# Dilated attention on one core: which operand of the value matmul is loaded and which one streams

## The chip, the core and the metric

The kernel is a whole decoder block in one launch on one core of a Trainium2 chip. The metric is device microseconds of the launch, the median of a few runs. TensorE multiplies: it loads one operand into its array as weights and streams the other through it, and writes to PSUM. VectorE and ScalarE copy from PSUM to SBUF and do the element-wise work, GpSimd and SyncE issue DMAs here.

## The reference

Only the attention branch matters here. For each of three dilation patterns a query at position *s* attends to keys of the same residue class in its own block of 128 (sub-sampled) positions and in the block before.

```python
DILATION_PATTERNS = ((128, 1), (512, 4), (2048, 16))   # 8 heads of 64, SEQ 2048
...
    s = jnp.einsum('bnqrhd,bnkrhd->bnrhqk', qb, kc) * head_dim ** -0.5 + bias
    s = jnp.where(mask, s, NEG_INF)
    m = jnp.max(s, axis=-1, keepdims=True)
    p = jnp.exp(s - m)
    l = jnp.sum(p, axis=-1)
    o = jnp.einsum('bnrhqk,bnkrhd->bnqrhd', p, vc) / jnp.transpose(l, (0, 1, 4, 2, 3))[..., None]
```

The division by `l` and the softmax over the three patterns are done later, in the stage that merges the branches. What attention stores for every pattern is the undivided `p @ v`, the maximum and the sum, for each token and head.

## The kernel before

`program` runs its stages one after the other, with a barrier between them: modulation, projection, state-space branch, attention (`stage_attention`), merge, routing, experts, output. All data are float32.

Attention works in 48 **units** of 128 queries: units 0 to 15 are dilation 1, 16 to 31 dilation 4, 32 to 47 dilation 16. A unit has four **steps**, each for a pair of heads, so there are 192 steps `m`. `has_prev` says whether a unit has a block of keys before its own: units 1 to 15 and twelve of units 16 to 31 have one (27 units, 108 steps), the others (21 units, 84 steps) have not, and their steps are half as large in the keys. There is no scheduler; each engine runs the list that the code writes, and semaphores tie them. For a step TensorE does these groups:

- **S** (`scores`, L1078): two matmuls, one head in the upper and one in the lower 64 rows of the array. With dilation 4 and 16 the queries and keys are read with a stride.
- **T** (`turn`, L1088): four transposes (two without a block before) of the probabilities, so that the keys lie on partitions.
- **V** (`values`, L1103): four matmuls (two without). The weights are 128 keys x 64 columns of `v`, the stream is the 128 columns of the turned probabilities, and the output is turned: 64 head channels on partitions, 128 queries along the row. Two heads of a pair go to the two halves of the array's columns. The profile records each such float32 matmul as two instructions, a transpose as one.
- **Q** (`turn_qk`, L1059): four transposes of the next unit's queries or keys, in steps 0 and 1 of units 0 to 14.
- **O** (`turn_o`, L1067): four transposes at the end of each unit that turn the finished output of the unit before back.

In a step, TensorE's list is S of step m+2, Q if there is one, T of step m, V of step m-1, and O in the last step of a unit. T, Q and O all go through a single PSUM tile each: Q and O share `ps_qk`, so that a Q waits until VectorE has emptied the O ahead of it, and the reverse.

VectorE adds the bias and takes the maximum (`bias_max`, L1144 to L1147), copies queries and keys out (`evac_qk`, L1130) and copies the finished output from `ps_qk` to `osb` (`evac_o`, L1153). ScalarE does the exponentials (L1183), copies the turned probabilities out (L1195) and copies the turned output from `ps_o` to `oT` (`evac_oT`, L1174). GpSimd stores `osb`.

Of the kernel before, what the change touches and what calls it, by code (L numbers as in the profile page):

```python
# [8 lines left out]
ACT = mybir.ActivationFunctionType  # L9
# [5 lines left out]
P = 128  # L15
# [947 lines left out]
def stage_attention(nc, g, A, S):  # L963
# [5 lines left out]
    with Ctx(nc) as c:  # L969
# [3 lines left out]
        pT = [c.sb(f"probsT{b}", [P, 2, 2, P]) for b in range(2)]  # L973
        nm = [c.sb(f"negmax{b}", [P, 2]) for b in range(4)]
        osb = [c.sb(f"osb{b}", [P, AW + 2 * NH]) for b in range(4)]
        oT = [c.sb(f"oT{b}", [P, NP_, P]) for b in range(2)]
        tick = c.sb("tick", [P, 4])
        ps_t = c.ps("ps_qk", [P, NP_, P])
        ps_s = [c.ps(f"ps_s{b}", [P, 2 * P]) for b in range(4)]
        ps_p = [c.ps(f"ps_p{b}", [P, 2, 2, P]) for b in range(2)]  # L980
        ps_o = c.ps("ps_o", [P, NP_, P])
        t_ps, t_ev = c.sem("turned_psum"), c.sem("turned_out")
        ot_d = c.sem("oT_done")
        mx = c.sem("max_done")
        s_ps, s_sb = c.sem("s_psum"), c.sem("s_biased")
        ex = c.sem("exp_done")
# [4 lines left out]
        order = ["q0", "k0"]  # L991
        for u in range(NU):
            order += [f"q{u + 1}", f"k{u + 1}"] if u + 1 < NT else []
            order += [f"o{u - 1}"] if u else []
        order += [f"o{NU - 1}"]

        def turned(name):

            return order.index(name) + 1
# [33 lines left out]
        with nc.Block() as block:  # L1033
# [10 lines left out]
            @block.gpsimd  # L1044
            def _(pool):
                for u in range(NU):
                    pool.wait_ge(t_ev, turned(f"o{u}"))
                    pool.dma_start(step_tokens(S["o"][u // NT], u, 0, AW + 2 * NH), osb[u % 4][:, :]).then_inc(o_st[u % 4], 16)
                for b in range(4):
                    pool.wait_ge(o_st[b], 16 * NU // 4)  # L1050

            @block.tensor
            def _(pe):
                def turn_qk(u, h):
                    pe.wait_ge(qk_in[u % 2], 16 * (u // 2 + 1))
                    if turned("qk"[h] + str(u)) > 1:
                        pe.wait_ge(t_ev, turned("qk"[h] + str(u)) - 1)
                    for n in range(NP_):
                        mm = nc.tensor.transpose(ps_t[:, n, :], qk[u % 2][:, (NP_ * h + n) * P:(NP_ * h + n + 1) * P],  # L1059
                                                 g["ident"][:, :])  # L1060
                    mm.then_inc(t_ps, 1)

                def turn_o(u):
                    pe.wait_ge(ot_d, u + 1)
                    pe.wait_ge(t_ev, turned(f"o{u}") - 1)
                    for n in range(NP_):
                        mm = nc.tensor.transpose(ps_t[:, n, :], oT[u % 2][:, n, :], g["ident"][:, :])  # L1067
                    mm.then_inc(t_ps, 1)

                def scores(m):  # L1070
                    u, j = m // NP_, m % NP_
                    if u <= NT and j == 0:
                        pe.wait_ge(t_ev, turned(f"k{min(u, NT - 1)}"))
                    if m > 1:
                        pe.wait_ge(s_sb, m - 1)
                    for h in range(2):
                        lo, hi = HD * h, HD * h + HD
                        mm = nc.tensor.matmul(slot(m, h)[:, (0 if has_prev(u) else P):], queries(u, lo, hi, j),  # L1078
                                              keys(u, lo, hi, j), start=True, stop=True)
                    mm.then_inc(s_ps, 1)  # L1080

                def turn(m):
                    pe.wait_ge(ex, m + 1)
                    if m > 1:
                        pe.wait_ge(p_sb, m - 1)
                    for h in range(2):
                        for w in range(0 if has_prev(m // NP_) else 1, 2):
                            mm = nc.tensor.transpose(ps_p[m % 2][:, h, w, :], pr[m % 4][:, h, w * P:(w + 1) * P],  # L1088
                                                     g["ident"][:, :])
                    mm.then_inc(p_ps, 1)  # L1090

                def values(m):
                    u, j = m // NP_, m % NP_
                    if j == 0:
                        pe.wait_ge(v_in[u % 4], 16 * (u // 4 + 1))
                        if u:
                            pe.wait_ge(ot_d, u)
                    pe.wait_ge(p_sb, m + 1)
                    has = has_prev(u)
                    for w in range(0 if has else 1, 2):  # L1100
                        for h in range(2):
                            hh = head(j, h)
                            mm = nc.tensor.matmul(ps_o[HD * h:HD * h + HD, j, :], vv[(u - 1 + w) % 4][:, hh * HD:(hh + 1) * HD],  # L1103
                                                  pT[m % 2][:, h, w, :], start=not (has and w), stop=w == 1)
                    mm.then_inc(pv, 1)

                turn_qk(0, 0)
                turn_qk(0, 1)
                scores(0)
                scores(1)  # L1110
                for m in range(NP_ * NU):
                    u, j = m // NP_, m % NP_
                    if m + 2 < NP_ * NU:
                        scores(m + 2)
                    if j < 2 and u + 1 < NT:
                        turn_qk(u + 1, j)
                    turn(m)
                    if m:
                        values(m - 1)
                    if j == 3 and u:  # L1120
                        turn_o(u - 1)
                values(NP_ * NU - 1)
                turn_o(NU - 1)

            @block.vector
            def _(v):
                def evac_qk(u, h):
                    v.wait_ge(t_ps, turned("qk"[h] + str(u)))
                    dst = (qT, kT)[h][:, :, P * u:P * u + P]
                    v.tensor_copy(dst, ps_t[:, :, :]).then_inc(t_ev, 1)  # L1130

                def bias_max(m):
                    u, j, b = m // NP_, m % NP_, m % 4
                    p, r = u // NT, u % 4
                    k0 = 0 if has_prev(u) else P
                    if j == 0 and u >= 4:
                        v.wait_ge(o_st[r], 16 * (u // 4))
                    if m > 3:
                        v.wait_ge(p_ps, m - 3)
                    v.wait_ge(s_ps, m + 1)  # L1140
                    v.memset(tick[:, b:b + 1], 0.0)
                    for h in range(2):
                        hh = head(j, h)
                        v.tensor_tensor_reduce(pr[b][:, h, k0:], slot(m, h)[:, k0:], g["bias"][:, p, hh, k0:], 1.0, -3e38,  # L1144
                                               ALU.add, ALU.max, osb[r][:, AW + hh:AW + hh + 1]).then_inc(mx, 1)
                    v.wait_ge(mx, 2 * m + 2)
                    v.tensor_scalar(nm[b][:, :], osb[r][:, AW + head(j, 0):AW + head(j, 1) + 1], -1.0, None,  # L1147
                                    ALU.mult).then_inc(s_sb, 1)

                def evac_o(u):  # L1150
                    v.wait_ge(t_ps, turned(f"o{u}"))
                    v.wait_ge(ex, NP_ * u + NP_)
                    v.tensor_copy(osb[u % 4][:, 0:AW], ps_t[:, :, :].rearrange("p h d -> p (h d)")).then_inc(t_ev, 1)  # L1153

                v.wait_ge(g["bias_in"], 16 * len(DILS))
                evac_qk(0, 0)
                evac_qk(0, 1)
                for m in range(NP_ * NU):
                    u, j = m // NP_, m % NP_
                    bias_max(m)  # L1160
                    if j == 0 and u > 1:
                        evac_o(u - 2)
                    if j in (1, 2) and u + 1 < NT:
                        evac_qk(u + 1, j - 1)
                evac_o(NU - 2)
                evac_o(NU - 1)

            @block.scalar
            def _(act):
                def evac_oT(u):  # L1170
                    act.wait_ge(pv, NP_ * u + NP_)
                    if u > 1:
                        act.wait_ge(t_ps, turned(f"o{u - 2}"))
                    nc.scalar.activation(oT[u % 2][:, :, :], ps_o[:, :, :], ACT.Copy).then_inc(ot_d, 1)  # L1174

                for m in range(NP_ * NU + 1):
                    u, j = m // NP_, m % NP_
                    if m < NP_ * NU:
# [5 lines left out]
                                                     bias=nm[m % 4][:, h:h + 1],  # L1184
                                                     accum_out=osb[u % 4][:, AW + NH + hh:AW + NH + hh + 1])
                        e.then_inc(ex, 1)
                    if j == 1 and u:
                        evac_oT(u - 1)
                    if m:
                        q = m - 1  # L1190
                        act.wait_ge(p_ps, m)
# [1 line left out]
                            act.wait_ge(pv, q - 1)  # L1193
                        w0 = 0 if has_prev(q // NP_) else 1
                        nc.scalar.activation(pT[q % 2][:, :, w0:, :], ps_p[q % 2][:, :, w0:, :], ACT.Copy).then_inc(p_sb, 1)  # L1195
                evac_oT(NU - 1)


def stage_ssm(nc, g, A, S):
# [1275 lines left out]
```

## Time and profile before

| | us |
|---|---|
| median of three runs (3465.98 to 3471.45) | 3469.02 |
| the profiled execution, its own time | 3473.07 |
| its span, first to last instruction | 3471.2 |
| TensorE busy | 2940.7 (85%) |
| VectorE busy | 1779.6 (51%) |
| ScalarE busy | 1245.9 (36%) |
| V, the value matmuls: first to last start in the span | 1122.7 to 1545.5 |

The profiled execution is 1.9 us longer than its span, and 4.05 us above the median. Attention is about an eighth of the span. Busy time of TensorE in the table is the time in which at least one of its matmul instructions runs, by a model of their ends; it does not tell how densely the array is fed. The granted clock of TensorE is given as a share of full speed: 1.00 is 2.4 GHz and 0.50 is 1.2 GHz, and there is nothing between.

### The profile page before, as it was taken

To read this page: it belongs to the slowest core of one execution; us is meant where nothing else is said; L and a number is where in the kernel's file an instruction comes from. 1 tells how busy PE (TensorE), PEld (TensorE's weight loads), DVE (VectorE), ACT (ScalarE), POOL (GpSimd) and SP (SyncE) were. 2 spreads that over 40 slices of the span, in tenths; PEclk is the share of its full clock that TensorE was granted. 3 is DMA by queue.
4 is the path that set the end of the run, shared out by engine and by line. 5 is a ranking of instruction groups with operands and counts; after the bars stand their busy time and mean duration, and the time that the engine had idled before them with its cause. 6 is when DMAs were issued, how large, how long until landed. Compare 5 with 4: busy or idle time off the path is not lost. (4 is left out here: it accounts for less than half of the span.)

```text
span 3471.2 us, 43892 instructions
## 1 busy us (share of the span) xinstructions
PE 2940.7 (85%) x13682; PEld 2158.2 (62%) x13683; DVE 1779.6 (51%) x3552; ACT 1245.9 (36%) x2161; POOL 354.3 (10%) x477
## 2 busy tenths in 40 slices
PE   5788998999967999987989989579899999898840
PEld 2267787887856665554555555457777777776630
DVE  6643634343124654435555555455655565657656
ACT  0221102111112766641222222244645455455633
POOL 5401101111000000000000000010001010000024
PEclk8899999999988999758999999679999999999975
DMA  7772423212167321115233222356855556668768
GB/s 210 266 249 81 149 73 127 85 67 85 61 240 256 117 75 57 63 60 190 86 103 110 85 92 97 145 182 221 311 199 178 197 184 235 218 240 310 294 230 290
DMA packets 234059, 565.54 MB, mean 163 GB/s; under 512 B 38307, under 2 KB 73139, under 8 KB 227292
## 3 DMA queue, kind: packets, MB, share of 16 engines
q1 hardware_dynamic: 202972, 466.19, 38.8%
q0 software_dynamic: 19168, 65.43, 5.3%
q10 hardware_dynamic: 11808, 32.51, 2.4%
q8 instruction: 60, 0.98, 0.1%
q14 instruction: 51, 0.42, 0.0%
HBM read 438.85 MB, written 142.52 MB: 167 GB/s over the span
## 5 line engine op out<-in xcount | busy, mean ns | idle before, releaser
L857 PE MATMUL pso<-w_in_hi,h_hi 128*128 128x512 f32 x1024 | 411.3, 402 | 25.2 <-issue 12.5
L857 PE MATMUL pso<-w_in_lo,h_hi 128*128 128x512 f32 x1024 | 406.3, 397 | 0.0
L857 PE MATMUL pso<-w_in_hi,h_lo 128*128 128x512 f32 x1024 | 403.3, 394 | 0.0
L1799 DVE TENSOR_TENSOR w_lo<-w_lo,w_hi (+1 forms) x132 | 293.2, 2282 | 0.0
L1793 ACT ACTIVATE w_hi<-w_lo (+1 forms) x132 | 241.3, 1901 | 88.0 <-DMA w_lo<-in_w_dram 87.8
L857 PEld LDWEIGHTS pso<-w_in_hi,h_hi 128*128 128x128 f32 x1024 | 195.9, 191 | 68.2 <-issue 21.5
L2260 DVE TENSOR_TENSOR w_lo<-w_raw,w_hi 128x2048 fp32r<-128x2048 f32 x100 | 224.4, 2284 | 22.9 <-ACT w_hi L2218 22.9
L2174 PE MATMUL ps_g<-w_hi,xgT_hi 128*128 x400 | 179.8, 450 | 65.2 <-DVE w_lo L1799 54.0
L857 PEld LDWEIGHTS pso<-w_in_lo,h_hi 128*128 128x128 f32 x1024 | 195.2, 191 | 44.9
L857 PEld LDWEIGHTS pso<-w_in_hi,h_lo 128*128 128x128 f32 x1024 | 195.7, 191 | 42.6
L1183 ACT ACTIVATE probs<-probs,negmax 128x256 f32<-128x256 f32 (+1 forms) x384 | 173.2, 454 | 116.1 <-DVE negmax L1147 116.0
L2218 ACT ACTIVATE w_hi<-w_raw 128x2048 fp32r<-128x2048 f32 x100 | 185.5, 1907 | 0.0
L2174 PE MATMUL ps_g<-w_hi,xgT_lo 128*128 x400 | 174.0, 435 | 0.0
L2155 PE MATMUL ps_y<-w_hi,actT_hi 128*128 128x512 f32 x400 | 162.2, 406 | 13.0 <-DVE w_lo L2260 13.0
L2174 PE MATMUL ps_g<-w_lo,xgT_hi 128*128 x400 | 172.8, 432 | 0.0
L1078 PE MATMUL ps_s<-kT_all,qT_all 64*128 64x256 f32 (+1 forms) x768 | 171.3, 530 | 1.4 <-DVE kT_all L1130 1.0
L906 DVE TENSOR_SCALAR h_exact<-pst,acol,bcol 128x128 f32<-128x128 f32 x256 | 84.4, 401 | 155.7 <-PE pst L850 151.8
L2174 PE MATMUL ps_u<-w_hi,xgT_lo 128*128 x400 | 158.6, 396 | 0.0
L2174 PE MATMUL ps_u<-w_hi,xgT_hi 128*128 x400 | 158.5, 396 | 0.0
L2174 PE MATMUL ps_u<-w_lo,xgT_hi 128*128 x400 | 158.5, 396 | 0.0
L2155 PE MATMUL ps_y<-w_lo,actT_hi 128*128 128x512 f32 x400 | 157.1, 393 | 0.0
L2155 PE MATMUL ps_y<-w_hi,actT_lo 128*128 128x512 f32 x400 | 156.6, 392 | 0.0
(372 smaller groups left out, 5367.4 us busy)
## 6 DMA issues: line engine op xcount, KB each, us to landing
w_lo<-in_w_dram SPq DMA_DIRECT2D x64, 2048.0 KB, 14.6
w_raw<-in_w_dram SPq DMA_DIRECT2D x32, 2048.0 KB, 8.9
s_yb<-yo ACTq DMA_DIRECT2D x50, 512.0 KB, 4.7
wmod<-in_w_mod_dram SPq DMA_DIRECT2D x48, 512.0 KB, 5.6
rec<-s_rec SPq DMA_DIRECT2D x32, 704.0 KB, 4.3
xt<-in_x_dram SPq DMA_DIRECT2D x32, 512.0 KB, 5.3
w_raw<-in_w_in_dram SPq DMA_DIRECT2D x32, 512.0 KB, 4.9
s_qkvu<-proj_st SPq DMA_DIRECT2D x16, 1024.0 KB, 4.7
```

The source lines that it names most:

```text
L857: mm = nc.tensor.matmul(pso[n][:, :], a[b][:, k, :], w[:, k, cols], start=k == 0 and m == 0, stop=k == KD - 1 and m == 2)
L906: v.tensor_scalar(h[:, k, :], pst[k // 4][:, k % 4, :], g["acol"][:, 0, k:k + 1], g["bcol"][:, 0, k:k + 1], ALU.mult, ALU.add).then_inc(ht, 1)
L1078: mm = nc.tensor.matmul(slot(m, h)[:, (0 if has_prev(u) else P):], queries(u, lo, hi, j), keys(u, lo, hi, j), start=True, stop=True)
L1183: e = nc.scalar.activation(pr[m % 4][:, h, k0:], pr[m % 4][:, h, k0:], ACT.Exp, bias=nm[m % 4][:, h:h + 1], accum_out=osb[u % 4][:, AW + N ...
L1793: nc.scalar.activation(w13_piece(E["hi13"], side, j), w13_piece(E["lo13"], side, j).bitcast(F32), ACT.Copy).then_inc(E["hi_d"], 1)
L1799: v.tensor_tensor(w13_piece(E["lo13"], side, j), w13_piece(E["lo13"], side, j).bitcast(F32), w13_piece(E["hi13"], side, j), ALU.subtract). ...
L2155: mm = nc.tensor.matmul(psY[:, h, :], a[:, k, :], w[:, k, 512 * h:512 * h + 512], start=k == 0 and q == 0, stop=k == KE - 1 and q == 2)
L2174: mm = nc.tensor.matmul(o[:, :], xp[:, k, :], wp[:, ds(side, 1), m, k, :].rearrange("p a n -> p (a n)"), start=k == 0 and q == 0, stop=k = ...
L2218: nc.scalar.activation(w2_piece(w2h, j), w2_piece(w2r, j), ACT.Copy).then_inc(w2h_d[j], 1)
L2260: v.tensor_tensor(w2_piece(w2l, j), w2_piece(w2r, j), w2_piece(w2h, j), ALU.subtract).then_inc(w2l_d[j], 1)
```

## The change

The operands of V change places. The turned probabilities (128 keys x 128 queries) become the weights and 64 columns of `v` stream, so that `ps_o` holds the output as it is stored: queries on partitions, all eight heads along the row. `ps_o` is copied straight to `osb` by VectorE. O, the tile `oT` and ScalarE's copy into it go away, and with them O's turns in the order of `ps_qk`. VectorE's copy of unit u-1 stands after the second `bias_max` of unit u; it was the copy of unit u-2 after the first one.

```diff
-        oT = [c.sb(f"oT{b}", [P, NP_, P]) for b in range(2)]
...
-        ps_o = c.ps("ps_o", [P, NP_, P])
+        ps_o = c.ps("ps_o", [P, NH, HD])
...
-            order += [f"o{u - 1}"] if u else []
-        order += [f"o{NU - 1}"]
...
-                def turn_o(u):
-                    pe.wait_ge(ot_d, u + 1)
-                    pe.wait_ge(t_ev, turned(f"o{u}") - 1)
-                    for n in range(NP_):
-                        mm = nc.tensor.transpose(ps_t[:, n, :], oT[u % 2][:, n, :], g["ident"][:, :])
...
                         if u:
-                            pe.wait_ge(ot_d, u)
+                            pe.wait_ge(o_ev, u)
                     pe.wait_ge(p_sb, m + 1)
                     has = has_prev(u)
-                    for w in range(0 if has else 1, 2):
-                        for h in range(2):
-                            hh = head(j, h)
-                            mm = nc.tensor.matmul(ps_o[HD * h:HD * h + HD, j, :], vv[(u - 1 + w) % 4][:, hh * HD:(hh + 1) * HD],
-                                                  pT[m % 2][:, h, w, :], start=not (has and w), stop=w == 1)
+                    for h in range(2):
+                        hh = head(j, h)
+                        for w in range(0 if has else 1, 2):
+                            mm = nc.tensor.matmul(ps_o[:, hh, :], pT[m % 2][:, h, w, :], vv[(u - 1 + w) % 4][:, hh * HD:(hh + 1) * HD],
+                                                  start=not (has and w), stop=w == 1)
...
-                    if j == 3 and u:
-                        turn_o(u - 1)
...
                 def evac_o(u):
-                    v.wait_ge(t_ps, turned(f"o{u}"))
+                    v.wait_ge(pv, NP_ * u + NP_)
                     v.wait_ge(ex, NP_ * u + NP_)
-                    v.tensor_copy(osb[u % 4][:, 0:AW], ps_t[:, :, :].rearrange("p h d -> p (h d)")).then_inc(t_ev, 1)
+                    v.tensor_copy(osb[u % 4][:, 0:AW], ps_o[:, :, :].rearrange("p h d -> p (h d)")).then_inc(o_ev, 1)
...
-                    if j == 0 and u > 1:
-                        evac_o(u - 2)
+                    if j == 1 and u:
+                        evac_o(u - 1)
...
-                def evac_oT(u):
-                    act.wait_ge(pv, NP_ * u + NP_)
-                    if u > 1:
-                        act.wait_ge(t_ps, turned(f"o{u - 2}"))
-                    nc.scalar.activation(oT[u % 2][:, :, :], ps_o[:, :, :], ACT.Copy).then_inc(ot_d, 1)
```

On TensorE, at the border between two units of dilation 1, this stands before (line, instruction, output and inputs, shape of the output, count):

```order
L1078 MATMUL ps_s<-kT_all,qT_all 128x256 x2
L1088 MATMUL ps_p<-ident,probs 128x128 x4
L1103 MATMUL ps_o<-probsT,v 64x128 x4
L1067 MATMUL ps_qk<-ident,oT 128x128 x4
L1078 MATMUL ps_s<-kT_all,qT_all 128x256 x2
L1059 MATMUL ps_qk<-ident,qk 128x128 x4
L1088 MATMUL ps_p<-ident,probs 128x128 x4
```

and this after, where the lines of the file are some tens lower:

```order
L1068 MATMUL ps_s<-kT_all,qT_all 128x256 x2
L1078 MATMUL ps_p<-ident,probs 128x128 x4
L1093 MATMUL ps_o<-v,probsT 128x64 x4
L1068 MATMUL ps_s<-kT_all,qT_all 128x256 x2
L1056 MATMUL ps_qk<-ident,qk 128x128 x4
L1078 MATMUL ps_p<-ident,probs 128x128 x4
```

S, Q and T stand as they stood. O is gone, and V writes 128 partitions x 64 where it wrote 64 x 128.

On VectorE, around the copy of the finished output in the first steps of a unit of dilation 1, before:

```order
L1147 TENSOR_SCALAR negmax<-osb 128x2
L1153 COPY osb<-ps_qk 128x512
L1141 MEMSET tick 128x1
L1144 ISA probs,osb<-ps_s,bias 128x256
L1144 ISA osb 128x1
L1144 ISA probs,osb<-ps_s,bias 128x256
L1144 ISA osb 128x1
L1147 TENSOR_SCALAR negmax<-osb 128x2
L1130 COPY qT_all<-ps_qk 128x4x128
```

and after:

```order
L1128 MEMSET tick 128x1
L1131 ISA probs,osb<-ps_s,bias 128x256
L1131 ISA osb 128x1
L1131 ISA probs,osb<-ps_s,bias 128x256
L1131 ISA osb 128x1
L1134 TENSOR_SCALAR negmax<-osb 128x2
L1140 COPY osb<-ps_o 128x512
L1117 COPY qT_all<-ps_qk 128x4x128
```

The copy to `osb` has moved behind the bias and maximum of the second step, right ahead of the copy of the queries, which stood there alone.

## Rows read from the trace of the kernel before

**Rows 1.** The page: its first line.
```profile
span 3471.2 us, 43892 instructions
```

**Rows 2.** Stretches of attention: length, busy time (count) by engine, granted clock, DMA.
```profile
1125.00:1200.00 75.00, 73.06 (x636) 48.63 (x634) 46.79 (x228) 54.92 (x178) 4.34 (x8) 1.00 0.36 115
...
1412.00:1436.00 24.00, 22.04 (x150) 13.64 (x149) 11.51 (x87) 17.46 (x75) 1.62 (x3) 1.00 0.27 84
1437.00:1546.00 109.00, 108.96 (x534) 61.76 (x532) 40.71 (x295) 59.59 (x250) 6.48 (x12) 0.50 0.17 55
```

**Rows 3.** TensorE's groups in order, dilation 1: start, length, line, count, [idle before].
```profile
1195.56 0.66 PE L1088 MATMUL ps_p<-ident,probs 128*128 128x128 f32 x4
1196.15 0.66 PE L1103 MATMUL ps_o<-probsT,v 128*64 128x128 f32 x8
1196.74 0.66 PE L1067 MATMUL ps_qk<-ident,oT 128*128 128x128 f32 x4
1197.32 0.70 PE L1078 MATMUL ps_s<-kT_all,qT_all 64*128 64x256 f32 x4
1198.27 0.63 PE L1059 MATMUL ps_qk<-ident,qk 128*128 128x128 f32 x4 [0.24 <-DVE osb L1153]
...
1199.85 0.70 PE L1078 MATMUL ps_s<-kT_all,qT_all 64*128 64x256 f32 x4
1200.48 0.65 PE L1059 MATMUL ps_qk<-ident,qk 128*128 128x128 f32 x4
...
1201.50 0.33 PE L1103 MATMUL ps_o<-probsT,v 128*64 128x128 f32 x2
```

**Rows 4.** TensorE in the stretch granted 0.50, dilation 16.
```profile
1491.74 1.12 PE L1067 MATMUL ps_qk<-ident,oT 128*128 128x128 f32 x4
1492.79 0.81 PE L1078 MATMUL ps_s<-kT_all,qT_all 64*128 64x128 f32 x4
1493.53 0.69 PE L1088 MATMUL ps_p<-ident,probs 128*128 128x128 f32 x2
1494.15 0.70 PE L1103 MATMUL ps_o<-probsT,v 128*64 128x128 f32 x4
1494.77 0.81 PE L1078 MATMUL ps_s<-kT_all,qT_all 64*128 64x128 f32 x4
```

**Rows 5.** TensorE in the state-space stage: transposes, then whole-array float32 matmuls.
```profile
1008.36 0.38 PE L1278 MATMUL psU<-ident,ug 128*128 128x128 f32 x2
1008.58 1.06 PE L1289 MATMUL psB<-uT,rec 128*128 128x128 f32 x8
1009.47 0.60 PE L1297 MATMUL psY<-rec,uT 128*128 128x256 f32 x2
```

**Rows 6.** TensorE in the merge stage: 128 columns of weights, 36 columns streamed.
```profile
1659.60 1.98 PE L1562 MATMUL psBS<-w_router,x2T 128*128 128x36 f32 x16 [0.74 <-ACT x2T L1642]
```

**Rows 7.** L1919 alone, 128 columns of weights, 64 streamed: busy PE, PEld, clock, DMA.
```profile
2248.00:2263.00 15.00, 13.89 (x64) 13.73 (x64) 0.50 0.35 137
```

**Rows 8.** TensorE in dilation 16 at full clock, one unit from V to V.
```profile
1419.79 0.44 PE L1103 MATMUL ps_o<-probsT,v 128*64 128x128 f32 x4 [0.40 <-ACT probsT L1195]
1420.15 0.80 PE L1078 MATMUL ps_s<-kT_all,qT_all 64*128 64x128 f32 x4
1420.88 0.44 PE L1088 MATMUL ps_p<-ident,probs 128*128 128x128 f32 x2
1421.25 0.44 PE L1103 MATMUL ps_o<-probsT,v 128*64 128x128 f32 x4
...
1426.91 0.44 PE L1103 MATMUL ps_o<-probsT,v 128*64 128x128 f32 x4 [0.40 <-ACT probsT L1195]
```

**Rows 9.** The end of O and its copy, dilation 1, from the timeline of all engines.
```profile
1134.52 0.70 PE L1078 MATMUL ps_s<-kT_all,qT_all 64*128 64x256 f32 x4
1134.62 0.69 DVE L1153 COPY osb<-ps_qk 128x512 f32<-128x512 f32 x1 [2.44 <-PE ps_qk L1067]
```

More of the change, by code:

```diff
@@ L980, in stage_attention @@
         ps_p = [c.ps(f"ps_p{b}", [P, 2, 2, P]) for b in range(2)]
-        ps_o = c.ps("ps_o", [P, NP_, P])
+        ps_o = c.ps("ps_o", [P, NH, HD])
         t_ps, t_ev = c.sem("turned_psum"), c.sem("turned_out")
-        ot_d = c.sem("oT_done")
+        o_ev = c.sem("o_out")
         mx = c.sem("max_done")
@@ L1046, in _ @@
                 for u in range(NU):
-                    pool.wait_ge(t_ev, turned(f"o{u}"))
+                    pool.wait_ge(o_ev, u + 1)
                     pool.dma_start(step_tokens(S["o"][u // NT], u, 0, AW + 2 * NH), osb[u % 4][:, :]).then_inc(o_st[u % 4], 16)
@@ L1060, in turn_qk @@
                                                  g["ident"][:, :])
-                    mm.then_inc(t_ps, 1)
-                def turn_o(u):
-                    pe.wait_ge(ot_d, u + 1)
-                    pe.wait_ge(t_ev, turned(f"o{u}") - 1)
-                    for n in range(NP_):
-                        mm = nc.tensor.transpose(ps_t[:, n, :], oT[u % 2][:, n, :], g["ident"][:, :])
                     mm.then_inc(t_ps, 1)
@@ L1119, in _ @@
                         values(m - 1)
-                    if j == 3 and u:
-                        turn_o(u - 1)
                 values(NP_ * NU - 1)
-                turn_o(NU - 1)
             @block.vector
@@ L1160, in _ @@
                     bias_max(m)
-                    if j == 0 and u > 1:
-                        evac_o(u - 2)
+                    if j == 1 and u:
+                        evac_o(u - 1)
                     if j in (1, 2) and u + 1 < NT:
                         evac_qk(u + 1, j - 1)
-                evac_o(NU - 2)
                 evac_o(NU - 1)
@@ L1186, in _ @@
                         e.then_inc(ex, 1)
-                    if j == 1 and u:
-                        evac_oT(u - 1)
                     if m:
@@ L1195, in _ @@
                         nc.scalar.activation(pT[q % 2][:, :, w0:, :], ps_p[q % 2][:, :, w0:, :], ACT.Copy).then_inc(p_sb, 1)
-                evac_oT(NU - 1)
 def stage_ssm(nc, g, A, S):
```

## The prediction

> **What bounds the kernel now.** The page gives the span [rows 1]; attention lies in it between barriers, so what is gained or lost in attention reaches the end one for one, and only its own profile matters. I read the stretches of that stage first [rows 2]. TensorE is busy 73.06 of 75 us in dilation 1 and 108.96 of 109 us in the last part, VectorE and ScalarE far less. Busy time alone would not prove a bound, since the ends of matmuls are modelled, so I then read TensorE's groups one by one, from start to start [rows 3, 4]. They follow each other without a gap at the same distances in every unit; the only idle time of dilation 1 is 0.24 us before Q, released by VectorE's copy of the turned output. So attention costs the sum of TensorE's groups, plus a few named waits. The third thing to see is the granted clock [rows 2]: 1.00 up to 1436 us, 24 us into dilation 16, and 0.50 from 1437 us to the end.
>
> **The price of a group.** At full clock in dilation 1 [rows 3]: T 0.59 us (1195.56 to 1196.15), V 0.59, O 0.58, S 0.63 (1199.85 to 1200.48). Q and T, eight transposes, together take 1.02 (1200.48 to 1201.50). Four more transposes thus cost 0.43, or 0.108 each, and a group of four has 0.16 on top. This 0.16 is paid when the next group uses the array in another division: T uses all of it, V halves of its columns, S halves of its rows, while Q and T, which use it alike, pay once. At half clock [rows 4]: O 1.05, S 0.74, T of two transposes 0.62, V 0.62; so a transpose is (1.05 - 0.62)/2 = 0.215 and the surcharge 0.19.
>
> **Removed.** 48 O groups and ScalarE's copies to `oT`. ScalarE is not the bound, so its copies are worth nothing by themselves. An O is 0.58 at full clock, 1.05 at half.
>
> **V, the price that is unknown.** No V of the new form (128 columns of weights, 64 streamed) is in attention. The upper bound is a matmul instruction with both at 128 columns: eight in 0.89 us, 0.111 each [rows 5]. There two transposes ahead of them take 0.22 and no surcharge, so going from transposes to whole-array matmuls is free. The lower bound would be that the stream sets the price, half of 0.111, 0.055. Against it stands L1562: 128 columns of weights and only 36 streamed, and 16 of them still take 1.98 us, the tail of the last included, 0.12 each at most [rows 6]. With a stream of a quarter the price does not fall, so I take 0.111 at full clock. At half clock L1919 has exactly the new form, 64 in 13.89 us, 0.217 each [rows 7]. Today's V pays far less, since its two heads run side by side: eight in 0.59 with the surcharge.
>
> The Trainium skill states in TensorE: Matmul & The Clock Gate, section LDWEIGHTS (loading the stationary operand), that a weight load takes about its number of columns divided by 1.2, in ns, whatever the rows: 107 ns for 128 columns, 53 for 64. It speaks against this change, which doubles the columns loaded, and the 0.111 us of this case agrees; the row at half clock does not, 0.217 against 0.107. By the rule the 64 steps at half clock would cost 27 us less than by the row, and the sum below would come out at 3473; I go by the row.
>
> **T and V together.** With V on the whole array T and V form one group and one surcharge goes. A step with a block before, full clock: 0.16 + 4 x 0.108 + 8 x 0.111 = 1.48, against 0.59 + 0.59 = 1.18: +0.30. Without one: 0.16 + 0.22 + 0.44 = 0.82, against 0.37 + 0.36 = 0.73 [rows 8]: +0.09. Without one at half clock: 0.19 + 0.43 + 4 x 0.217 = 1.49, against 1.24: +0.25. If the surcharge stays after all, 128 x 0.16 + 64 x 0.19 = 33 us come on top.
>
> **The moved copy.** VectorE's copy of the output follows the last V of a unit now, and the copy of the queries is queued behind it. The Q of the keys in step 1 waits for both. Today the copy starts 0.10 us after the start of the S that hides it and takes 0.69 [rows 9], and the stretch from that S to Q is 0.95 instead of 0.63 [rows 3]: a wait of 0.32 for one copy. With a second copy of the same size in the chain the wait is 0.32 + 0.69 = 1.01. In units 1 to 14 this costs 14 x 0.69 = 9.7 us. Dilation 4 and 16 have no Q; what waits behind the copy there is the next `bias_max`, whose result TensorE needs a step later. The output's store and its buffer come no later than now.
>
> **The sum.** Dilation 1: 60 steps x 0.30 + 4 x 0.09 = 18.4, less 16 x 0.58 = 9.3 for O, plus 9.7 of wait: +18.8. Dilation 4: 48 x 0.30 + 16 x 0.09 = 15.8, less 9.3: +6.5. Dilation 16 hangs on the clock. A unit at full clock is 7.12 now [rows 8], of which 4 x 1.46 + 0.58 = 6.42 is groups and 0.70 waits; at half clock 4 x 1.98 + 1.05 = 8.97. Now that is 24 us at full clock (3.4 units) and 12.6 units of 8.97, 137 us in all. After, a unit is 4 x (0.73 + 0.82) = 6.2 plus 0 to 0.7 of waits, say 6.5, at full clock, and 4 x (0.74 + 1.49) = 8.92 at half.
>
> The clock is the part that no row prices in advance. Before it fell, TensorE ran half-size groups with S in strides, O once a unit, and 0.70 us of waits a unit [rows 8]; in dilation 1 and 4, with full-size groups, it held. After the change dilation 16 has no O, and its V spends more time for the same products while weights load. I take it that the clock goes on entering dilation 16: 16 x 8.92 = 142.7, +5.7. If it goes after 24 us as now: 24 + 12.3 x 8.92 = 133.7, -3.3.
>
> Together +18.8 + 6.5 + 5.7 = +31 on 3473.07, the profiled execution's own time, which is 4.05 above the median: 3504 in its terms, **3500** in the median's. With the clock lost 24 us later it is 3491. This case's own range is 3486 to 3506.
>
> **Rivals.**
> - *The clock holds through dilation 16.* For it: the waits there shrink, and T and V run back to back. Against it: O, the fullest group of a unit, is gone. All 16 units at 6.2 to 6.9 are 99 to 110 us against 137, so the sum is +25.3 - 38 to +25.3 - 27: 3456 to 3467. This is the case on the other side: it turns the result wherever the clock survives about 13 of the 16 units.
> - *The clock falls already in dilation 4.* For it: V there is 0.89 us for products that took 0.43 without the surcharge, so that dilation 4 comes nearer to what dilation 16 was when it fell; four units without a block before lie in it. Against it: it held there throughout. At half clock a step with a block before has 0.19 + 0.86 + 1.74 = 2.79 for T and V, against 1.48, and one without 1.49 against 0.82; S, at 0.73 and 0.74 in dilation 16, is taken as unchanged. Four units lose 12 x 1.31 + 4 x 0.67 = 18 us, so 3518 to 3574 for 4 to 16 units.
> - *The surcharge between T and V stays:* 3533. It is spoken against by the free passage in [rows 5].
> - *The stream sets V's price,* 0.055 at full and half of 0.217 at half clock: 944 instructions x 0.056 and 256 x 0.11 less, 81 us, 3419. The 36 columns of [rows 6] speak against it.
> - *V's price does not slow with the clock,* 0.111 also at 1.2 GHz: 256 x 0.106 = 27 us less, 3473, no change. The stretch at half clock shows the opposite [rows 7]. This is what the skill's section LDWEIGHTS named above would make of it.
>
> **How the numbers follow.** Forecast 0.43, clock lost in dilation 4 0.24, clock held 0.22, surcharge kept 0.05, stream price 0.04, price that does not slow 0.02. A measurement of this kernel can tell about 0.2%, 7 us, from no change, so "same" is 3462 to 3476. Of the case with a held clock two thirds fall below: faster 0.15 + 0.04 = 0.19, say 0.2. Same is the rest of it and the last case, 0.09, say 0.1. Slower 0.7. The range of 3454 to 3552 leaves out the stream price, 0.04, and the part of the loss in dilation 4 that comes before its middle, 0.12, together under 0.2.
>
> **What would show it.** In the changed profile's groups: T to V 0.44 apart at full clock, V to S 1.05 with a block before and about 0.6 without; Q in step 1 of units 1 to 14 about 1.64 after the S ahead of it, released by VectorE; no O; units of dilation 1 about 10.2 long where they are 8.97; V at half clock 0.217 an instruction. Wrong would make it above all a granted clock that falls at another place than the start of dilation 16, then a V under 0.1 an instruction, and last a gap between T and V.

## The result and the profile after

| | before | after |
|---|---|---|
| median, same chip, four runs each (us) | 3470.23 (3465.98 to 3474.69) | 3449.64 (3444.6 to 3452.47) |
| ratio, with its 95% interval | | 0.9935 (0.992 to 0.9951) |
| span of the profiled execution (us) | 3471.2 | 3442.9 |

The change is faster by 0.65%, where 3500 was forecast. To compare kernels inside attention I use the start of each unit's first V, from the trace: the 16 units of dilation 1, the 16 of dilation 4, and from the first V of dilation 16 to the end of the last.

| first V to first V (us) | dilation 1 | dilation 4 | dilation 16 | sum |
|---|---|---|---|---|
| before | 140.7 | 149.3 | 133.3 | 423.3 |
| after | 155.3 | 150.8 | 98.1 | 404.2 |
| difference | +14.6 | +1.5 | -35.2 | -19.1 |
| forecast | +18.8 | +6.5 | +5.7 | +31 |

The spans differ by 28.3 us, 9 more than attention does. That part lies ahead of and behind attention, where the code is the same: the first V starts at 1122.67 before and 1117.69 after, and between 1114 and 1124 in all profiled executions of this study. In the table, too, one term is only in part the change's: attention is entered at a granted clock of 0.50, which rose 0.5 us ahead of the first V before and 2.1 behind it after. Unit 0 is 7.06 before and 8.70 after; these 1.64 are in the +14.6.

The first line of the page after, beside [rows 1]:

```profile
span 3442.9 us, 43366 instructions
```

Stretches of attention after, with the columns of [rows 2]. The first line lies in dilation 1, the second in dilation 4, the last two in dilation 16:

```profile
1120.00:1195.00 75.00, 68.72 (x540) 56.01 (x538) 42.11 (x203) 47.80 (x151) 3.81 (x8) 1.00 0.33 102
1285.00:1345.00 60.00, 60.00 (x373) 44.50 (x374) 26.21 (x156) 37.67 (x125) 3.24 (x6) 1.00 0.16 54
1424.00:1436.00 12.00, 11.77 (x78) 9.30 (x77) 6.33 (x48) 9.21 (x40) 0.95 (x2) 1.00 0.25 88
1437.00:1517.00 80.00, 78.46 (x515) 62.42 (x516) 43.22 (x318) 59.52 (x260) 6.49 (x12) 1.00 0.25 83
```

In [rows 2] the granted clock is 0.50 from 1437 us on. Here it is 1.00 up to 1519 us, 3 us before the last V ends. TensorE's groups in dilation 1, with both Qs of a unit, against [rows 3]:

```profile
1189.97 0.66 PE L1078 MATMUL ps_p<-ident,probs 128*128 128x128 f32 x4
1190.46 1.00 PE L1093 MATMUL ps_o<-v,probsT 128*128 128x64 f32 x8
1191.39 0.70 PE L1068 MATMUL ps_s<-kT_all,qT_all 64*128 64x256 f32 x4
1192.03 0.66 PE L1056 MATMUL ps_qk<-ident,qk 128*128 128x128 f32 x4
1192.52 0.60 PE L1078 MATMUL ps_p<-ident,probs 128*128 128x128 f32 x4
1192.96 1.00 PE L1093 MATMUL ps_o<-v,probsT 128*128 128x64 f32 x8
1193.89 0.70 PE L1068 MATMUL ps_s<-kT_all,qT_all 64*128 64x256 f32 x4
1195.43 0.63 PE L1056 MATMUL ps_qk<-ident,qk 128*128 128x128 f32 x4 [0.84 <-DVE qT_all L1117]
```

V to the next group is 0.93 us where it was 0.59; T to V is 0.49 after an S and 0.44 after a Q; the Q of step 1 starts 1.54 after its S. The two copies ahead of that Q, from the timeline of all engines:

```profile
1194.00 0.69 DVE L1140 COPY osb<-ps_o 128x512 f32<-128x512 f32 x1 [2.79 <-PE ps_o L1093]
1194.61 0.68 DVE L1117 COPY qT_all<-ps_qk 128x512 f32<-128x512 f32 x1
```

The same wait summed by the view of waits for TensorE over all of attention (total, times, longest):

```profile
PE ps_qk L1056 <- DVE qT_all L1117: 12.7, 15, 0.9
```

In dilation 16 the kernel before waits around the first V of each unit. [rows 8] show one wait of 0.40 us a unit, ahead of that V, 7.12 apart. What leads to it, from the timeline of all engines before:

```profile
1416.65 0.69 DVE L1153 COPY osb<-ps_qk 128x512 f32<-128x512 f32 x1 [1.54 <-PE ps_qk L1067]
1418.01 0.40 ACT L1183 ACTIVATE probs<-probs,negmax 128x128 f32<-128x128 f32 x1 [1.72 <-DVE negmax L1147]
1418.03 0.80 PE L1078 MATMUL ps_s<-kT_all,qT_all 64*128 64x128 f32 x4
1418.80 0.57 ACT L1174 ACTIVATE oT<-ps_o 128x512 f32<-128x512 f32 x1
1418.94 0.44 PE L1088 MATMUL ps_p<-ident,probs 128*128 128x128 f32 x2
1419.28 0.36 ACT L1195 ACTIVATE probsT<-ps_p 128x256 f32<-128x256 f32 x1
```

VectorE's copy delays the next maximum and with it the exponentials. T comes 0.91 after its S, where 0.73 is usual. Then ScalarE does `evac_oT`, 0.57, before it copies the turned probabilities that V waits for, and V comes 0.85 after T, where 0.37 is usual. After, that V follows its T by 0.27 like every other. The delay of a T stays, one step later, but no `evac_oT` stands behind it:

```profile
1429.00 0.80 PE L1068 MATMUL ps_s<-kT_all,qT_all 64*128 64x128 f32 x4
1429.73 0.44 PE L1078 MATMUL ps_p<-ident,probs 128*128 128x128 f32 x2
1430.00 0.56 PE L1093 MATMUL ps_o<-v,probsT 128*128 128x64 f32 x4
1430.49 0.80 PE L1068 MATMUL ps_s<-kT_all,qT_all 64*128 64x128 f32 x4
1431.40 0.44 PE L1078 MATMUL ps_p<-ident,probs 128*128 128x128 f32 x2
1431.67 0.65 PE L1093 MATMUL ps_o<-v,probsT 128*128 128x64 f32 x4
1432.26 0.80 PE L1068 MATMUL ps_s<-kT_all,qT_all 64*128 64x128 f32 x4
```

Of 0.70 us of waits in a unit 0.28 are left (S to T 0.91, V to S 0.59 instead of 0.49), and a unit is 6.22 to 6.23.

So all of the gain is in dilation 16, and it goes with the clock. The theory to test is that in the kernel before these waits lost the clock, and that the change kept it by shortening them. Its rivals: that the new V itself holds the clock, or that having no O on TensorE does. Two edits of the change can have shortened the waits, the move of VectorE's copy and the end of `evac_oT`.

### The profile page after: what moved, and what is told of

Read it like the earlier page. It is cut to its first block and busy times, and to the rows that moved or that the text cites. A ratio compares the mean times of both kernels' runs of the same rounds, so it can differ in the third digit from the quotient of the medians.

```text
span 3442.9 us, 43366 instructions
## 1 busy us (share of the span) xinstructions
PE 2902.3 (84%) x13490; PEld 2201.9 (64%) x13491; DVE 1779.2 (52%) x3552; ACT 1230.6 (36%) x2113; POOL 356.4 (10%) x477
## 5 line engine op out<-in xcount | busy, mean ns | idle before, releaser
L1093 PE MATMUL ps_o<-v,probsT 128*128 128x64 f32 x1200 | 158.0, 269 | 0.0
```

Of the source, the lines that this page charges most:

```text
L1093: mm = nc.tensor.matmul(ps_o[:, hh, :], pT[m % 2][:, h, w, :], vv[(u - 1 + w) % 4][:, hh * HD:(hh + 1) * HD], start=not (has and w), stop= ...
```

## The experiments

Line numbers in the rows of an experiment are those of its own kernel, some lines off where lines were added: in the rows below V is L1093, L1094 or L1099.

**e1: the kernel before, with each T of dilation 16 done twice.** It adds useless work to TensorE and takes nothing away.

```diff
-                    for h in range(2):
+                    for h in [0, 1] * (2 if m >= 2 * NP_ * NT else 1):
```

> The kernel before, with every transpose of T in dilation 16 done twice into the same place; nothing else is changed, the output is the same. Theory A (most of the gain in dilation 16 is the clock): the added work keeps the clock at 1.00, a unit of dilation 16 is 4 x (0.73 + 0.59 + 0.36) + 0.58 = 7.3 us plus at most 0.7 of waits instead of 8.97 at half clock, so the kernel gets 9 to 20 us faster by doing more, 3450 to 3461. Theory B (the gain is O, its copies and waits, the clock is a side effect): the added transposes only cost, 64 x 0.22 us at full or 64 x 0.43 us at half clock, 3484 to 3498.

Measured 3454.42 (3449.01 to 3458.67), ratio to before 0.9939 (0.9919 to 0.996). Units of dilation 16 take 7.56 us, all of them, at full clock:

```profile
1410.00:1525.00 115.00, 112.08 (x794) 75.49 (x794) 50.98 (x375) 76.77 (x322) 8.10 (x15) 1.00 0.20 66
```

More work at the same place is faster by 0.6%: dilation 16 falls from 133.3 to 117.1 us. By groups alone a unit would be 7.30, so 0.26 us of waits are left of 0.70. Neither the new V nor the missing O is needed to hold the clock; useless work in place of most of the waits is enough.

**e2: the changed kernel, with TensorE paused once at the start of dilation 16** for eight memsets on GpSimd. It takes the clock away and leaves every group as it is.

```diff
+        pad, pz = c.sb("pad", [P, 1024]), c.sem("paused")
...
+                    if u == 32:
+                        pool.wait_ge(pv, NP_ * 32)
+                        for k in range(8):
+                            nc.gpsimd.memset(pad[:, :], 0.0).then_inc(pz, 1)
+                            pool.wait_ge(pz, k + 1)
...
+                    if m == NP_ * 32 + 1:
+                        pe.wait_ge(pz, 8)
```

> The changed kernel; TensorE waits once, at the start of dilation 16, for a chain of eight memsets on GpSimd (some 7 to 10 us). Theory A: the clock falls in the pause and does not come back, units of dilation 16 are 8.92 us at half clock instead of 6.22, so 16 x 2.7 = 43 us plus the pause: about 3500, the time that was forecast. Theory B, or a clock that comes back within a few us: the pause alone, 3457 to 3462.

Measured 3490.91 (3487.22 to 3495.59), ratio 1.0045 (1.0028 to 1.0062). The unit with the pause is 18.10 us, 9.9 longer; all that follow are 8.43 instead of 6.23. The stretch of the pause, and the one behind it:

```profile
1424.00:1438.00 14.00, 4.36 (x34) 3.68 (x33) 3.20 (x13) 3.46 (x15) 8.16 (x9) 0.68 0.11 39
1450.00:1565.00 115.00, 115.00 (x547) 96.40 (x546) 45.59 (x333) 63.00 (x271) 7.03 (x13) 0.50 0.18 59
```

TensorE is busy all of 115 us and the clock does not come back. One pause of 10 us costs 10 + 15 x 2.2 = 43 us. This is also the kernel that I had forecast, dilation 16 wholly at half clock, so its groups price that forecast:

```profile
1503.93 0.69 PE L1084 MATMUL ps_p<-ident,probs 128*128 128x128 f32 x2
1504.41 0.96 PE L1099 MATMUL ps_o<-v,probsT 128*128 128x64 f32 x4
1505.30 0.81 PE L1074 MATMUL ps_s<-kT_all,qT_all 64*128 64x128 f32 x4
1506.04 0.69 PE L1084 MATMUL ps_p<-ident,probs 128*128 128x128 f32 x2
```

Four instructions of V take 0.89 us, 0.22 each, as [rows 7] said. The Trainium skill, in TensorE: Matmul & The Clock Gate, section LDWEIGHTS (loading the stationary operand), would have a load of 128 columns take 0.107 (128 / 1.2 ns, an estimate by its rule); at full clock the trace agrees (0.93 for eight), at 1.2 GHz it does not.

**e3: the changed kernel, with V as before.** The output is turned again in PSUM and is stored turned: the turn back is left out of the computation.

```diff
-        ps_o = c.ps("ps_o", [P, NH, HD])
+        ps_o = c.ps("ps_o", [P, NP_, P])
...
-                    for h in range(2):
-                        hh = head(j, h)
-                        for w in range(0 if has else 1, 2):
-                            mm = nc.tensor.matmul(ps_o[:, hh, :], pT[m % 2][:, h, w, :], vv[(u - 1 + w) % 4][:, hh * HD:(hh + 1) * HD],
-                                                  start=not (has and w), stop=w == 1)
+                    for w in range(0 if has else 1, 2):
+                        for h in range(2):
+                            hh = head(j, h)
+                            mm = nc.tensor.matmul(ps_o[HD * h:HD * h + HD, j, :], vv[(u - 1 + w) % 4][:, hh * HD:(hh + 1) * HD],
+                                                  pT[m % 2][:, h, w, :], start=not (has and w), stop=w == 1)
```

> The changed kernel with V as it was before (weights from v, stream of turned probabilities, two halves of the columns); O stays out and the output is stored turned, so the turn of the output is left out. It prices O and its copy apart from V. If the clock holds in dilation 16: units there are 4 x (0.73 + 0.37 + 0.36) = 5.9 us, dilation 1 about 9.0, dilation 4 about 34.7 per four units, about 3416. If it is lost as in the kernel before, units at half clock are 7.9 us, about 3449. Theory A says that O's removal alone does not decide which, theory B expects the first, since O and its waits are the whole gain.

Measured 3413.64 (3412.07 to 3419.41), ratio 0.9825 (0.9808 to 0.9841). The sections are 142.8, 138.2 and 94.8 us, 28.3 less than after; the clock holds:

```profile
1400.00:1490.00 90.00, 88.22 (x594) 54.31 (x592) 49.87 (x368) 67.14 (x298) 7.57 (x14) 1.00 0.25 85
```

So the new form of V is the dear part of the change (12.5, 12.6 and 3.3 us by section; without unit 0, which e3 ran mostly at half clock, 11.1 against 8.7, the first is about 15). The clock holds with either form once O and `evac_oT` are gone and VectorE's copy has moved. The rival that the new V holds it has fallen. The Trainium skill, in TensorEngine Tiling (Array Packing), section When to Use Tiling, advises for 64 streamed columns to swap the operands and to use two column tiles. That is the form before, and this run agrees with it: V itself is cheaper by 28 us in that form. The turn back of the output, which the block needs, e3 doesn't pay.

**e4: the changed kernel, with the copy of the output behind the copy of queries and keys.**

```diff
-                    if j == 1 and u:
-                        evac_o(u - 1)
                     if j in (1, 2) and u + 1 < NT:
                         evac_qk(u + 1, j - 1)
+                    if j == 1 and u:
+                        evac_o(u - 1)
```

> The changed kernel with VectorE's copy of the finished output moved behind the copy of the queries instead of ahead of it. Both theories: the wait of 0.9 us before Q in step 1 of units 1 to 14 goes, 14 x 0.9 = 13 us, about 3437. Rival: V of the next unit, which waits for the copy of the output, takes the place of the wait, and the time stays at 3449.

Measured 3432.75 (3426.63 to 3435.2), ratio 0.9875 (0.9857 to 0.9894). A unit of dilation 1 falls from 9.99 to 9.11; dilation 4 and 16 stay (150.8 and 97.6). Q now follows its S in step 1 as it does in step 0:

```profile
1192.33 0.70 PE L1068 MATMUL ps_s<-kT_all,qT_all 64*128 64x256 f32 x4
1192.96 0.66 PE L1056 MATMUL ps_qk<-ident,qk 128*128 128x128 f32 x4
1193.46 0.60 PE L1078 MATMUL ps_p<-ident,probs 128*128 128x128 f32 x4
```

The wait of 0.9 a unit was wholly a matter of two lines' order, and is not part of the new form.

**e5: the kernel before, with its copy of the output one step later in dilation 4 and 16.** V and O stay as they were.

```diff
-                    if j == 0 and u > 1:
+                    if j == (1 if u >= NT else 0) and u > 1:
                         evac_o(u - 2)
```

> The kernel before, with VectorE's copy of the finished output one step later (after the second instead of the first bias and maximum of a unit) in dilation 4 and 16. O, V and ScalarE's copy stay. It takes away the 0.70 us of waits in a unit of dilation 16. Theory A (those waits lost the clock, not O and not the form of V): units of dilation 16 become 6.42 us at a clock that holds, 16 x 6.42 = 103 us instead of 137, about 3437. Rival (the clock holds only because O is gone or V loads more): it falls as before, only 3 to 4 units gain 0.7 us, about 3468.

Measured 3431.35 (3427.76 to 3432.1), ratio 0.9873 (0.9853 to 0.9893). The waits of [rows 8] are gone, a unit of dilation 16 is 6.48 with O in it (6.42 by groups alone), and the clock holds from the first unit to the last:

```profile
1408.00:1508.00 100.00, 99.55 (x680) 63.06 (x680) 53.88 (x377) 78.37 (x323) 8.10 (x15) 1.00 0.25 78
```

This is the run that settles what lost the clock before. One copy moved by one step gives more than the whole change (sections 140.7, 147.7, 100.7; sum 389.0 against 404.2 after). And where both kernels have their copy well placed, e4 (sum 391.2) and e5 (389.0) are 2.1 us apart. At a held clock, exchanging the operands of V is worth about nothing here: what goes with O comes back in V's longer groups. Each beside the kernel before in its own series, e4 is 41 us faster, e5 42 (1.25% and 1.27%), the change 21. The move does not have to be what kept the clock in the change: `evac_oT`, a link of the chain ahead of the 0.40 wait, goes there too, and no run takes one edit without the other in the changed kernel.

**e6 and e7: the changed kernel, with one (e6) or two (e7) useless copies of `ps_o` ahead of the real one on VectorE in dilation 16.** They put a wait back, with neither O nor the old V.

```diff
+        junk, jk = c.sb("junk_copy", [P, AW]), c.sem("junk_done")
...
+                    if u >= 2 * NT:
+                        for k in range(1):
+                            if u > 2 * NT or k:
+                                v.wait_ge(jk, 1 * (u - 2 * NT) + k)
+                            v.tensor_copy(junk[:, :], ps_o[:, :, :].rearrange("p h d -> p (h d)")).then_inc(jk, 1)
```

> The changed kernel; in dilation 16 VectorE first copies the finished output once more into a tile that nobody reads, so that the next bias and maximum come some 0.7 us later in every unit. Theory A: the waits come back (a unit of 6.9 us at full clock), the clock is lost with them, and units are 8.4 us at half clock, as in the run with the pause, where the wait is hidden: 3449 + 35 = about 3484. Rival (the clock holds because O is gone): 16 x 0.7 = 11 us, about 3460.

> As the run before with two more copies in place of one, 1.4 us a unit. Theory A: clock lost for certain, 3484 to 3487, hardly more than with one copy, since at half clock both are hidden. Rival: 16 x 1.4 = 22 us, about 3472.

Measured e6 3482.34 (3476.74 to 3490.6), ratio 1.0029 (1.0018 to 1.0041); e7 3495.72 (3488.25 to 3501.71), ratio 1.0058 (1.0039 to 1.0076). In e6 the first unit is 6.72 at full clock, the second 8.75 and all others 8.83, where 8.4 was expected:

```profile
1422.00:1427.00 5.00, 4.91 (x32) 3.86 (x32) 2.42 (x14) 3.75 (x17) 0.00 (x0) 1.00 0.15 54
1440.00:1550.00 110.00, 109.20 (x502) 87.93 (x500) 49.30 (x319) 57.42 (x246) 6.48 (x12) 0.50 0.17 57
```

The wait that came back is at another place than before: the first V of the second unit comes 0.77 after its T instead of 0.27, right behind the real copy's end, and the granted clock falls there, at 1427.5.

```profile
1426.64 0.68 DVE L1146 COPY osb<-ps_o 128x512 f32<-128x512 f32 x1
1426.65 0.44 PE L1079 MATMUL ps_p<-ident,probs 128*128 128x128 f32 x2
1427.42 1.00 PE L1094 MATMUL ps_o<-v,probsT 128*128 128x64 f32 x4 [0.33 <-issue]
```

One copy of 0.69 us a unit, off TensorE, costs 16 x 0.69 = 11 us at the most by its own length; the sum of the sections grew by 37.3 (404.2 to 441.5). About 6 of that is the wait that still shows at half clock (8.83 against 8.43 in e2), the rest is the clock. For e7 I had expected the second copy to be mostly hidden at half clock (3484 to 3487); it costs 9.56 - 8.83 = 0.73 us a unit. The groups of e7 show why:

```profile
1480.75 0.69 PE L1079 MATMUL ps_p<-ident,probs 128*128 128x128 f32 x2
1482.23 1.09 PE L1094 MATMUL ps_o<-v,probsT 128*128 128x64 f32 x4 [0.79 <-issue]
```

The first V of a unit waits until `ps_o` has been read out, and there is one `ps_o`. The chain is V, copies, next V; the first useless copy is partly covered (0.40 us a unit shows), the second not at all. The releaser that the view names is "issue"; that it is `ps_o` I read from the code, from which V it is, and from the price of a copy.

**e8: the changed kernel, with 32 of a head's 64 columns of `v` streamed.** Half of `p @ v` is left out, and VectorE copies half out.

```diff
-                            mm = nc.tensor.matmul(ps_o[:, hh, :], pT[m % 2][:, h, w, :], vv[(u - 1 + w) % 4][:, hh * HD:(hh + 1) * HD],
+                            mm = nc.tensor.matmul(ps_o[:, hh, 0:32], pT[m % 2][:, h, w, :], vv[(u - 1 + w) % 4][:, hh * HD:hh * HD + 32],
...
-                    v.tensor_copy(osb[u % 4][:, 0:AW], ps_o[:, :, :].rearrange("p h d -> p (h d)")).then_inc(o_ev, 1)
+                    v.tensor_copy(osb[u % 4][:, 0:AW].rearrange("p (h d) -> p h d", h=NH)[:, :, 0:32], ps_o[:, :, 0:32]).then_inc(o_ev, 1)
+
+                for b in range(4):
+                    v.memset(osb[b][:, 0:AW], 0.0)
```

> The changed kernel with 32 of the 64 columns of v streamed in every V and copied out, so half of the products p @ v is left out. Loads set the price of V: eight V instructions and the switch to S stay 0.93 us at full clock in dilation 1, and a unit of dilation 1 9.99 us. The rival, the stream, gives 0.5 to 0.7. Theory A adds that TensorE now does less in the same time, so the clock may go in dilation 16 and even in dilation 4, where nothing was lost before: 3484 if in dilation 16 alone, up to 3540 if in dilation 4 too, slower for half of the products. If only prices count: 3449.

Measured 3523.53 (3514.16 to 3528.91), ratio 1.0135 (1.0107 to 1.0162). In dilation 1, at full clock, V with half the stream takes 0.91 us to the next group, against 0.93:

```profile
1188.51 0.98 PE L1093 MATMUL ps_o<-v,probsT 128*128 128x32 f32 x8
1189.42 0.70 PE L1068 MATMUL ps_s<-kT_all,qT_all 64*128 64x256 f32 x4
```

So the stream does not set V's price, and that rival has fallen. That the loads set it fits the trace after, where the weight loads of a V start 0.112 us apart at full clock (0.215 at half, in e2). A unit of dilation 1 is 9.62, not the 9.99 expected, mostly because Q now waits less for the shorter copy (1.28 after its S instead of 1.54). The clock went by the worse of the two cases expected: it goes at the start of dilation 4, after 17 us in which TensorE counts as busy throughout, and stays away:

```profile
1262.00:1279.00 17.00, 17.00 (x128) 14.20 (x127) 8.04 (x55) 12.26 (x44) 1.08 (x2) 1.00 0.16 54
1290.00:1480.00 190.00, 190.00 (x815) 154.61 (x815) 55.37 (x346) 81.50 (x274) 7.56 (x14) 0.50 0.11 38
1495.00:1620.00 125.00, 124.99 (x611) 108.03 (x609) 47.07 (x374) 70.53 (x302) 8.10 (x15) 0.50 0.18 61
```

Half the products of V gone, and attention grows by 98 us, the median by 74. (9 of the 98 lie in units 0 and 1, as the clock rose only 24.6 us behind the first V. The part behind attention is 17 us shorter: the matmuls of the experts run 384 times each there, instead of 400, which I put down to how the wrong output is routed.) Waits are thus one way to lose the clock, and a shorter stream with no wait ahead of the fall another. The second rival, the loss in dilation 4, is thus possible with less streamed; how near the change itself is to it no run shows.

**e9 and e10: the pause of e2 at unit 8 of dilation 1, in the changed kernel (e9) and in the one before (e10).** One run each; the diff is that of e2 with 8 for 32 (in e10 GpSimd does it one unit earlier in its list).

> The changed kernel with the same pause (eight memsets, about 10 us without matmuls) at the start of unit 8, in dilation 1, in place of the one before dilation 16. If a lost clock stays lost with the new V in dilation 1 too: units of dilation 1 and 4 with a block before go to about 15 to 17 us, over 3560. If dilation 1 brings it back within a unit or two: 3449 + 10 + about 7, 3460 to 3475.

> The kernel before with the same pause at the same place. Its groups in dilation 1 follow each other with less time for loads, so the clock should come back within a unit: 3473 + 10 + about 5, 3483 to 3495. If it stays lost, over 3560.

Measured 3468.15 (e9) and 3491.07 (e10), beside 3468.22 for the kernel before on the same chip. In e9 the pause, the stretch behind it and the return:

```profile
1196.00:1206.00 10.00, 0.54 (x5) 0.40 (x4) 2.48 (x8) 1.43 (x5) 8.03 (x9) 0.75 0.17 53
1206.00:1212.00 6.00, 5.82 (x25) 4.41 (x25) 1.56 (x7) 1.69 (x5) 0.13 (x1) 0.50 0.26 87
1218.00:1224.00 6.00, 5.16 (x28) 3.95 (x28) 1.57 (x6) 1.11 (x4) 0.31 (x1) 0.71 0.08 18
1224.00:1230.00 6.00, 6.00 (x50) 5.14 (x51) 4.04 (x24) 4.99 (x16) 0.23 (x1) 1.00 0.53 161
```

The paused unit is 20.17, the next 15.68, and then all are 9.99 again. In e10 they are 18.57, 9.15 and 8.97: in this execution, with the old V, the clock is back one unit earlier.

```profile
1198.00:1204.00 6.00, 3.42 (x16) 2.44 (x18) 1.11 (x5) 0.26 (x1) 2.42 (x3) 0.50 0.02 5
1204.00:1210.00 6.00, 5.76 (x52) 3.71 (x49) 2.73 (x14) 3.71 (x11) 0.03 (x1) 1.00 0.23 82
```

In dilation 1 a lost clock returns with either form; in dilation 16 it did not return in any run. Whether the old form brings it back sooner, one execution of each does not show: on entering attention the clock rose between 0.5 us ahead of the first V and 7.8 behind it with the old form, and 1.6 to 8.3 behind it with the new one. Of e10's 23 us attention holds 10.4 (433.7 against 423.3); the rest is outside and is one execution's, so I draw nothing from its size. One unit of dilation 4 in e10 took 10.68 instead of 8.81: the granted clock was 0.50 from 1388.4 to 1395.2 us, 1.7 us behind the start of a V that had waited 0.33 for `probsT`. The kernel before has the same wait in dilation 4 and kept the clock there, so why it fell here is open.

## Why the prediction was wrong

- **The step that failed** is "I take it that the clock goes on entering dilation 16". It held to the end of attention: 98.1 us instead of the forecast's 139, 41 us of the miss. The reason given was that O, the fullest group, goes and that V spends more time for the same products. Both are true, and neither decided. I had read the 0.70 us of waits a unit in [rows 8] as a size to be carried along (0 to 0.7, "say 6.5"), not as the cause of the loss. e5 takes these waits away (0.06 left) and the clock holds with O and the old V in place; e1 fills most of them with useless work and it holds; e6 puts a wait of 0.50 into the changed kernel and it goes as the second unit begins. In the change 0.28 of the 0.70 are left.
- **A second step failed with it**, "ScalarE is not the bound, so its copies are worth nothing by themselves". `evac_oT` takes 0.57 us between the exponentials and the copy of `probsT` for which V waited 0.40, and it is gone in the change. The other edit on that chain is the move of VectorE's copy, which I had costed for dilation 1 alone; it parts the delay from `evac_oT` by a step, and e5 shows that it is enough in the kernel before. By the rows the end of `evac_oT` alone would have been enough too: the delay of 0.18 at T is still there, and V no longer waits. Which of the two did it in the change stays open, as no run has one without the other in the changed kernel.
- **The rival that came true** is the first, the held clock, with 3456 to 3467 for a chance of 0.22. It lay above the 3449.64 because it carried the terms of dilation 1 and 4, both too large.
- **V's price** was right: 0.111 an instruction forecast, 0.93 for eight measured. e8 shows that the stream does not set it.
- **The surcharge** was mis-sized. I let T and V pay 0.16 us once a step. T to V measures 0.49 after S, 0.05 above four transposes, and V to S 0.93, 0.04 above eight loads: 0.09 in place of 0.16. T and V together are 1.42, not 1.48, and 0.76, not 0.82. Over dilation 1 and 4 these 0.06 are 128 x 0.06 = 7.7 us; with the wait below, 1.4, that is close to the 9.2 by which the two sections came out lower. In part this is luck, as two terms that I had left out nearly cancel: the 1.64 of unit 0, and the waits of dilation 4, which are worth 1.6 in e5 (149.3 to 147.7). That the surcharge goes between T and V was right, but for the 0.05 behind an S.
- **The wait for the moved copy** was right in its place and chain, and a little large: Q 1.54 after S instead of 1.64, so 0.91 instead of 1.01. e4 removes it and gains 12.5 us in dilation 1.
- **The unit at half clock** was forecast at 8.92; e2 measures 8.43. The load of 0.217 and S were right; the surcharge of 0.19 was not paid in full here either (T to V 0.48, 0.05 above two transposes).
- **O and its copies** were priced at O's own length. With the clock held, e5 has O and the old V, e3 the old V without O. Between them lie 9.4 us in dilation 4 (147.7 and 138.2), the 16 x 0.58 of the forecast; 5.9 in dilation 16, where e3 has 0.23 us of waits a unit (6.07 against 5.84 by groups) and e5 has 0.06; and -2.2 in dilation 1, where e3 has the change's wait ahead of Q and began at half clock (unit 0 is 11.1 against 7.4). So the price was right where no new wait takes its place.
- **The other rivals** did not come about: the surcharge between T and V went, the stream does not set V's price (e8), and V's price does slow with the clock, 0.22 at 0.50 (e2). The loss in dilation 4 did not come in the change, but did in e8.

## What to carry to other kernels

Before pricing a change at either clock, ask which wait in the stretch goes away or comes in: here a copy of 0.69 us on an engine that was half idle decided between 6.2 and 8.8 us for the same unit. Where the granted clock falls in the middle of a uniform stretch, look first at the short waits of TensorE just ahead of the fall and try to move what causes them; that was worth 1.27% with one line (e5), more than a rewrite of the matmul. Follow such a wait back through every engine, also one that is far from being the bound: here ScalarE's copy was a link of it. And V cost nearly the same with 32 columns streamed as with 64 (0.91 and 0.93 us), so where exchanging operands saves a transposition, set the longer loads against it before anything else: here they came out equal.

## What the runs showed of the hardware that was not expected

- More TensorE work made the kernel faster (e1, ratio 0.9939), and less made it slower (e8, 1.0135, with half of V's stream gone).
- TensorE counted as busy for 190 of 190 us and 115 of 115 us at a granted clock of 0.50 (e8, e2): a full busy row does not mean that the clock will rise. A lost clock came back in dilation 1 in the unit of the pause (e10) or in the next (e9), in dilation 4 after 6.8 us in e10 but not in e8, and in dilation 16 not in 115 us (e2).
- The surcharge for a change of the array's division is 0.16 us behind transposes and a V of the old form [rows 3], and 0.04 behind the new V (0.93 for eight, against 8 x 0.111).
